# A two-layer hybrid trunk on one core: keys and queries stacked from parts in memory, and the modulation rows as quarters between the projection's units

## The chip, the cores and the metric

The kernel runs on one core of a Trainium2 chip, in one launch. The metric is the device time of that launch in microseconds, the median over runs. The engines are TensorE (PE; PEld are its weight loads), VectorE (DVE), ScalarE (ACT), GpSimd (POOL) and SyncE (SP), which mostly issues DMAs.

## The reference, cut to what matters

```python
for l in range(DEPTH):                                # two layers
    mod_l = split(silu(c) @ ada_w[l] + ada_b[l], 6)   # modulation rows, latent stream; mod_c for context
    hl, hc = modulate(rms_norm(xl, g[0]), mod_l[0], mod_l[1]), ...
    pc, pl = split(hc @ w_in[l]), split(hl @ w_in[l]) # one combined projection for four head groups
    diff attention | latent attention | gated linear attention (scan) | retention (scan)
    xl = xl + mod_l[2] * rms_norm(concat(four outputs) @ w_out[l], g[1])
    hl = modulate(rms_norm(xl, g[2]), mod_l[3], mod_l[4])
    xl = xl + mod_l[5] * rms_norm(swiglu(hl), g[3])   # and the same for xc where a layer follows
```

There are 1024 latent and 256 context tokens of width 1024. Differential attention has two softmax maps per head over queries and keys of 32 columns that are rotated by position; latent attention has one map per head over 96 columns. All is fp32; a product is made of three passes, high part by high part, high by low and low by high.

## The kernel before

The stages of a layer follow one another on all engines: `project`, `scan`, `stack`, `attend`, `finish`, `mix_out`, and then the feed-forward blocks. Between stages every engine signs a handover and waits for the four others.

**project.** TensorE works through a list of units, `UNITS[l]`: first features by blocks of 256 to 512 tokens (`FEATS`), then values by 128 tokens (`VALS`, 256 columns a unit, 50 of them in layer 0 and 46 in layer 1). A unit is 24 matmuls. Behind a unit stand its sides, `SIDES[l]`, short tasks of TensorE in a bank of their own with a copy by another engine: rotations (`perm`), gates, norms, the latent keys and values, and, among the values only, quarters of the modulation (`ada`) and their turn into columns (`turn`). A quarter is 128 columns of `ada_w`, 512 KB, which SP loads into the one buffer `P_ADA`; `load_ada` for the next quarter waits until TensorE has made the one before:

```python
def load_ada(l, j):
    if j:
        sp.wait_ge(sem("side_made"), SIDE_BASE[l] + side_index(l, "ada", j - 1) + 1)
    ...
    sp.dma_start(P_ADA, src[:, :, j % ADA_M * P:(j % ADA_M + 1) * P]).then_inc(sem("quarter_in"), 16)
```

Each layer's project has 20 quarters and 5 turns, one quarter behind every second value unit. Rotated features are added by POOL in `rotate` and written to memory (`qk_d` for the queries and keys of differential attention) through four slots `OS`. SP also loads the weights of later units (`load_item`, 512 KB for a feature, 1 MB for 256 value columns) and stores the values.

**scan** makes retention and gated linear attention; SP meanwhile brings queries, keys and values for attention from memory.

**stack** follows scan: ScalarE and VectorE split the differential queries and keys into a high and a low part; SP (16 DMAs) and copies then put three parts one under another on 96 partitions (`K_STACK`), so that one pass of TensorE makes a product; POOL copies the first tile's queries (`stage_queries`).

**attend** runs over query tiles, two of context (layer 0) and eight of latent tokens, twelve maps each; POOL copies the next tile's queries into `A_QM` and `Q_STACK` while a tile runs. SP stores each tile's outputs.

**finish** norms and gates the outputs in pairs of tiles: ScalarE squares, VectorE sums and scales, TensorE transposes, ScalarE and VectorE keep the two parts. Between tiles TensorE makes further modulation rows by chunks of 512 columns, 2 MB each: seven in layer 0, three in layer 1 (`modulate`, `turn_rows`; on ScalarE `keep_rows`, which stands behind `keep(i)` and ahead of the next pair's `square`).

Of the kernel before, what the change touches and what calls it, by code (L numbers as in the profile page):

```python
# [15 lines left out]
P = 128  # L16
# [8 lines left out]
NH = 4  # L25
# [59 lines left out]
def build(nc, t):  # L85

    ctx = ExitStack()
    with ctx:
# [10 lines left out]
        qk_d = nc.dram_tensor("qk_d", [4, P, N], F32).ap()  # L99
# [360 lines left out]

        def side_tasks(l):
# [46 lines left out]
        def staged(l):  # L508

            return [(l, x[0], x[1], x[2]) for x in SIDES[l]  # L510
                    if x[0] in ("keys", "vals", "nope") or x[0] == "perm" and x[1] not in GR_ROW]
# [63 lines left out]
        TMP = [[take(BANK) for _ in range(2)] for _ in range(2)]  # L575
        OS = [take(BANK) for _ in range(4)]
# [37 lines left out]
        SO = [take(NH * HD) for _ in range(4)]  # L614
        QDR = take(2, NT, P)
# [24 lines left out]
        A_QM = take(NH, P, parts=MQ)  # L640
# [3 lines left out]
        A_PT = [[take(NT, P) for _ in range(2)], [region(R_QKD + (2 + j) * N, NT, P) for j in range(2)]]  # L644
# [6 lines left out]
        K_STACK = [region_r(at, NH, N)[0:STACK] for at in (R_GR, R_GZ)]  # L651
        A_OUT = region(R_GZ + NH * N, NT, OUTS * HD)
        Q_AT = R_GZ + NH * N + NT * OUTS * HD
        Q_STACK = region_r(Q_AT, 2, NH, P)[0:STACK]
        Q_HI = Q_AT + 2 * NH * P
        assert Q_HI + 2 * N <= ARENA
        K_HI, K_LO = R_H, R_H + 2 * N
# [86 lines left out]
        def first_queries(l):  # L744

            return first_token(l, True), first_token(l, True) + P

# [17 lines left out]
        F_ADA = [take(KD, BANK) for _ in range(2)]  # L765
        F_ROWS = take(BANK)
# [4 lines left out]
        PREP_CHUNKS = NT // 2  # L771
        FIN_CHUNKS = (7, 3)
        prep_chunk = [ADA_FIRST // ADA_M, ADA_FIRST // ADA_M + PREP_CHUNKS + FIN_CHUNKS[0]]
        fin_chunk = [c + PREP_CHUNKS for c in prep_chunk]
        assert fin_chunk[1] + FIN_CHUNKS[1] == DEPTH * 6 * KD // ADA_M
        assert fin_chunk[0] + FIN_CHUNKS[0] >= 16
        fin_base = (0, NT)
        row_base = (0, FIN_CHUNKS[0])
        FIN_AFTER = ((0, 1, 3, 5, 7, 8, 9), (0, 2, 4))
# [7 lines left out]

        def chunks_after(l, i):
            return [c for c, at in enumerate(FIN_AFTER[l]) if at == i]
# [19 lines left out]
        def _(sp):  # L809
# [48 lines left out]
            def load_ada(l, j):  # L858
                if j:
                    sp.wait_ge(sem("side_made"), SIDE_BASE[l] + side_index(l, "ada", j - 1) + 1)  # L860
                src = t["ada_w"][prep_chunk[l] + j // ADA_M].rearrange("p (k n) -> p k n", k=KD)
                sp.dma_start(P_ADA, src[:, :, j % ADA_M * P:(j % ADA_M + 1) * P]).then_inc(sem("quarter_in"), 16)
# [4 lines left out]
            def project(l):  # L867
# [10 lines left out]
                for u in range(len(UNITS[l])):  # L878
# [13 lines left out]
            def scan(l):  # L892
# [15 lines left out]
                def bring(i):  # L908

                    if i < 2 * NH:  # L910
                        h, kr = i // 2, i % 2
                        dst = region(R_KM, 4, N)[HD:MQ, h, :] if kr else region(R_KM, 4, N)[0:HD, h, :]
                        src = kr_d if kr else kn_d[h // 2, h % 2 * HD:(h % 2 + 1) * HD, :]
                    elif i < 4 * NH:
                        h, qr = i // 2 - NH, i % 2
                        c0 = first_token(l, True)
                        dst = region(R_QM, 4, N)[HD:MQ, h, c0:N] if qr else region(R_QM, 4, N)[0:HD, h, c0:N]
                        src = qr_d[h * DK:(h + 1) * DK, c0:N] if qr else qn_d[h // 2, h % 2 * HD:(h % 2 + 1) * HD, c0:N]
                    elif i < 4 * NH + 4:
                        dst, src = region(R_QKD, 4, N)[:, i - 4 * NH, :], qk_d[i - 4 * NH]  # L920
                    else:
                        dst, src = region(R_VM, NT, 256), vm_d.rearrange("(t p) c -> p t c", p=P)
                    sp.dma_start(dst, src).then_inc(sem("brought"), 16)
                BRINGS = 4 * NH + 5
# [3 lines left out]
                for i in range(2 * NH, BRINGS):  # L928
                    bring(i)
# [6 lines left out]
                for r in rounds[4:]:  # L936
                    store(0, r)
                sp.wait_ge(sem("u_made"), base + 2 * NT)
                for i in range(2 * NH):
                    bring(i)  # L940
# [7 lines left out]
            def stack(l):  # L948
                sp.dma_start(region(R_VD, NT, 256), proj.rearrange("(t p) c -> p t c", p=P)[:, :, COL["dv"]:COL["dv"] + 256]
                             ).then_inc(sem("cols_in"), 16)  # L950
                sp.wait_ge(sem("qk_hi"), 3 * l + 2)
                for c in range(2):
                    for j in range(NH):
                        for part in (0, 2):
                            sp.dma_start(K_STACK[c][part * DK:(part + 1) * DK, j, :].bitcast(F32),
                                         region_r(K_HI, 2, N)[j * DK:(j + 1) * DK, c, :].bitcast(F32)).then_inc(sem("stack_in"), 16)
                sp.wait_ge(sem("cols_in"), 48 * l + 16)
                sp.wait_ge(sem("stack_in"), 16 * 4 * NH * (l + 1))
                handover("sp", sp)

            def attend(l):
                for a in att_loops(l):
                    with sp.Fori(0, a.count) as i:

                        sp.wait_ge(sem("att_kept"), a.heads(i, NH))
                        sp.dma_start(att.rearrange("(t p) c -> p t c", p=P)[:, a.first + i, :], A_OUT[:, a.first + i, :]
                                     ).then_inc(sem("att_out"), 16)
                    sp.wait_ge(sem("att_out"), 16 * (a.base + a.count))
                handover("sp", sp)

            def finish(l):
# [11 lines left out]
                def load_chunk(c):  # L983
                    if c >= 2:
                        sp.wait_ge(sem("rows_made"), row_base[l] + c - 1)
                    sp.dma_start(F_ADA[(row_base[l] + c) % 2].rearrange("p k n -> p (k n)"), t["ada_w"][fin_chunk[l] + c]
                                 ).then_inc(sem(f"ada_in{(row_base[l] + c) % 2}"), 16)
# [8 lines left out]
                for c in range(2):  # L996
                    load_chunk(c)
                for i in range(FIN_SLOTS, len(tiles)):
                    load_tile(i)
                for c in range(2, FIN_CHUNKS[l]):  # L1000
                    load_chunk(c)
# [45 lines left out]
            for l in range(DEPTH):  # L1047
                project(l)
                scan(l)
                stack(l)  # L1050
# [10 lines left out]
        def _(pe):  # L1061
# [73 lines left out]
            def project(l):  # L1135
# [6 lines left out]
                def side(s):  # L1142
# [37 lines left out]
                    elif kind == "ada":  # L1180
                        pe.wait_ge(sem("quarter_in"), 16 * (2 * NT * l + which + 1))
# [147 lines left out]
            def attend(l):  # L1329
                for a in att_loops(l):  # L1330
                    def scores(m, i, products, backs):
                        h, r = m // 3, m % 3
                        if m == 0:
# [1593 lines left out]
```

## Time and profile before

| | us |
|---|---|
| median of three runs | 3831.39 (3827.14 to 3834.98) |
| the profiled execution | 3840.04 |
| its span, first to last instruction | 3838.2 |
| busy in the span: TensorE, VectorE, ScalarE, GpSimd | 3463.9, 1681.7, 1541.0, 456.4 |
| mean granted TensorE clock | 0.938 of full |

The span is what the trace covers; the execution's own time is 1.8 us longer. A granted clock of 1.00 is TensorE's level of 2.4 GHz, 0.50 its level of 1.2 GHz.

### The profile page before, as it was taken

The page shows a single profiled execution, that of the slowest core. Times are in us where ns is not written, and L with a number is a line of the kernel's source. Part 1 is how long each engine was busy: PE and PEld are TensorE (multiplying, and loading weights), DVE is VectorE, ACT ScalarE, POOL GpSimd, SP SyncE. Part 2 cuts the span into 40 slices and gives each one's busy share as a digit, 9 for nine tenths or more (in the row PEclk, how much of TensorE's full clock was granted, in tenths as well). Part 3 has the DMA queues.
Part 4 walks back from the last instruction along what each step waited for, and adds up shares of the span by engine and source line. Part 5 has one row for each costly group of instructions (what it writes and reads, how often), then busy time and mean ns, then how long its engine had stood idle before and what let it go on. Part 6 is the DMA issues. An engine that isn't in the chain of part 4 may idle for free. (4 is left out here: it accounts for less than half of the span.)

```text
span 3838.2 us, 59519 instructions
## 1 busy us (share of the span) xinstructions
PE 3463.9 (90%) x22660; PEld 2934.1 (76%) x22660; DVE 1681.7 (44%) x2531; ACT 1541.0 (40%) x2455; POOL 456.4 (12%) x785
## 2 busy tenths in 40 slices
PE   6999987996699999999999899977994999999997
PEld 5878864775487878999999778965773778888886
DVE  4224135885443532553543334137885354324323
ACT  4232125886243432532532332136884433223322
POOL 0220023221101100100100121022211010000000
PEclk9999966998699999999999999968996999999999
DMA  6224341003413323433433414441003233234223
GB/s 213 51 70 131 113 127 47 9 5 119 158 61 134 118 85 104 156 117 129 154 124 106 110 59 129 121 133 42 8 8 143 85 137 98 87 99 142 93 93 104
DMA packets 218651, 385.87 MB, mean 101 GB/s; under 512 B 53825, under 2 KB 152065, under 8 KB 215809
## 3 DMA queue, kind: packets, MB, share of 16 engines
q1 hardware_dynamic: 202256, 326.69, 27.0%
q0 software_dynamic: 16240, 57.09, 4.1%
q8 instruction: 101, 1.65, 0.2%
q14 instruction: 54, 0.43, 0.0%
HBM read 322.18 MB, written 56.30 MB: 99 GB/s over the span
## 5 line engine op out<-in xcount | busy, mean ns | idle before, releaser
L1066 PE MATMUL psum<-part,part 128*128 128x512 f32 (+2 forms) x4304 | 1540.6, 358 | 66.6 <-DVE part L2101 57.4
L1067 PE MATMUL psum<-part,part 128*128 128x512 f32 (+2 forms) x4304 | 1512.6, 351 | 0.0
L1068 PE MATMUL psum<-part,part 128*128 128x512 f32 (+2 forms) x4304 | 1512.2, 351 | 0.0
L2101 DVE TENSOR_TENSOR part<-region,part 128x1024 fp32r<-128x1024 f32 (+4 forms) x466 | 566.8, 1218 | 1190.6 <-ACT part L1918 526.9
L1066 PEld LDWEIGHTS psum<-part,part 128*128 128x128 f32 x4304 | 819.4, 190 | 174.5 <-issue 83.0
L1067 PEld LDWEIGHTS psum<-part,part 128*128 128x128 f32 x4304 | 819.6, 190 | 86.6 <-issue 6.7
L1068 PEld LDWEIGHTS psum<-part,part 128*128 128x128 f32 x4304 | 818.9, 190 | 78.3
L1918 ACT CAST part<-region 128x1024 fp32r<-128x1024 f32 x220 | 231.0, 1050 | 449.1 <-PE psum L1068 439.1
L1825 ACT ACTIVATE region<-psum,region 128x1280 f32<-128x1280 f32 (+1 forms) x216 | 267.4, 1238 | 65.3 <-DVE region L2429 37.2
L1909 ACT CAST part<-region 128x1408 fp32r<-128x1408 f32 x80 | 109.9, 1373 | 380.9 <-DMA region<-in_ffn_out 266.4
L1834 ACT COPY region<-psum 128x512 f32<-128x512 f32 (+1 forms) x400 | 191.5, 516 | 98.2 <-PE psum L1369 89.7
L2429 DVE TENSOR_REDUCE region<-psum 128x1 f32<-128x1280 f32 (+1 forms) x152 | 200.3, 1319 | 52.1 <-PE psum L1352 52.0
L1352 PE MATMUL psum<-region,region 96*128 96x512 f32 (+1 forms) x400 | 166.0, 552 | 42.9 <-POOL region L2715 41.3
L2688 POOL CAST part<-part 32x128 fp32r (+1 forms) x432 | 138.3, 320 | 448.7 <-PE psum L1352 259.2
L1382 PE MATMUL psum<-region,region 128*64 128x128 f32 x2624 | 163.4, 279 | 30.2 <-ACT region L1825 29.4
L1369 PE MATMUL psum<-ident,region 128*128 128x128 f32 x1312 | 185.0, 278 | 3.6 <-DVE region L2441 2.9
L2790 POOL DMA_DIRECT2D region<-xdram x28 | 20.3, 728 | 1393.8 <-PE psum L1122 988.2
L1382 PEld LDWEIGHTS psum<-region,region 128*64 128x64 f32 x2624 | 145.0, 139 | 47.7 <-issue 41.4
L1369 PEld LDWEIGHTS psum<-ident,region 128*128 128x128 f32 x1312 | 154.9, 143 | 20.4 <-DVE region L2441 4.1
L1352 PEld LDWEIGHTS psum<-region,region 96*128 96x128 f32 x400 | 75.2, 204 | 110.2 <-issue 66.7
L1992 ACT CAST part<-region 128x512 fp32r<-128x512 f32 (+1 forms) x110 | 63.6, 578 | 210.0 <-DVE region L2612 210.0
L1352 PE MATMUL psum<-part,part 96*128 96x512 f32 (+1 forms) x400 | 120.0, 405 | 4.7 <-ACT region L1825 4.6
(213 smaller groups left out, 2888.5 us busy)
## 6 DMA issues: line engine op xcount, KB each, us to landing
region<-in_ffn_in SPq DMA_DIRECT2D x220, 512.0 KB, 3.3
region<-in_ffn_out SPq DMA_DIRECT2D x80, 704.0 KB, 4.0
region<-in_ada_w SPq DMA_DIRECT2D x14, 2048.0 KB, 14.4
region<-in_ada_w SPq DMA_DIRECT2D x40, 512.0 KB, 4.5
proj<-region SPq DMA_DIRECT2D x96, 128.0 KB, 2.9
region<-xdram POOLq DMA_DIRECT2D x20, 512.0 KB, 6.1
region<-in_w_out SPq DMA_DIRECT2D x16, 512.0 KB, 3.4
xdram<-region POOLq DMA_DIRECT2D x32, 256.0 KB, 2.5
```

Source lines behind the costliest of these rows:

```text
L1066: mm(out, a[0], b[0], start=start, stop=False)
L1067: mm(out, a[0], b[1], start=False, stop=False)
L1068: return mm(out, a[1], b[0], start=False, stop=stop)
L1352: last = mm(psum[:, at:at + w], q, k[:, c:c + w], start=True, stop=True)
L1369: last = nc.tensor.transpose(bank(a.bank(q, p))[:, (kt - first) * P:(kt - first + 1) * P], src[:, kt * P:(kt + 1) * P], ident[:])
L1382: last = mm(psum[(1 - w) * HD:(2 - w) * HD, at:at + P], v, A_PT[h % 2][w][:, kt, :], start=(kt == 0), stop=(kt == a.nk - 1), skip_group_ch ...
L1825: activation(out[:, 0:a.nk * P], psum[:, at:at + a.nk * P], ACT.Exp, bias=A_NM[:, m:m + 1], accum_out=A_L[:, m:m + 1]).then_inc(sem("exp_d ...
L1834: nc.scalar.copy(A_PT[h % 2][q % 2][:, first:end, :].rearrange("p a b -> p (a b)"), bank(a.bank(q, p), (end - first) * P)).then_inc(sem("p ...
L1918: nc.scalar.copy(region_r(WF[half][1], KD * P), region(WF[half][0], KD * P)).then_inc(sem(f"wf_hi{half}"), 1)
L2101: return v.tensor_tensor(lo, x, hi.bitcast(F32), ALU.subtract)
L2429: v.tensor_reduce(A_NM[:, m:m + 1], psum[:, at:at + a.nk * P], AX.X, ALU.max, negate=True).then_inc(sem("max_ready"), 1)
L2688: nc.gpsimd.tensor_copy(Q_STACK[part * DK:(part + 1) * DK, c, j, :], src.bitcast(F32))
```

## The change

The parts of the differential queries and keys are made in `project`: POOL adds the rotated sum, casts it to the high part and subtracts to get the low one, and writes both to memory (`hi_d`, `lo_d`), two slots and two DMAs for each rotation. `scan` loads the stacked keys straight from there with six DMAs, and the first tile's queries with ten more. The stage `stack` and its handover are gone. In `attend` SP loads the next tile's queries (ten DMAs a tile) in place of POOL's copies. The chunks of the modulation in `finish` are gone: all rows but the first four chunks are made as quarters in `project`, 48 with 12 turns in layer 0 and 32 with 8 in layer 1, spread from the feature units on, with at most three sides placed behind a unit. `P_ADA` stays the one buffer.

```diff
-        qk_d = nc.dram_tensor("qk_d", [4, P, N], F32).ap()
+        hi_d = nc.dram_tensor("hi_d", [4, P, N], F32).ap()
+        lo_d = nc.dram_tensor("lo_d", [4, P, N], F32).ap()
...
+        PREPARED = ((ADA_FIRST // ADA_M, 16), (16, DEPTH * 6 * KD // ADA_M))
+        SIDES_AT_ONCE = 3
+
+        def quarters(l):
+            return ADA_M * (PREPARED[l][1] - PREPARED[l][0])
...
-            for j in range(2 * NT):
-                out.append(("ada", j, 0, P, VAL_AT[l] + 3 + 2 * j))
+            columns = [256 if u[0] in VALS else u[3] for u in UNITS[l]]
+            first, last = GROUP_END[l], len(UNITS[l]) - 4
+            begin, end = sum(columns[:first]), sum(columns[:last])
+
+            def room_from(u):
+                while sum(x[4] == u for x in out) >= SIDES_AT_ONCE:
+                    u += 1
+                return u
+            at = first
+            for j in range(quarters(l)):
+                due = begin + (end - begin) * j / quarters(l)
+                while sum(columns[:at]) < due:
+                    at += 1
+                at = room_from(at)
+                out.append(("ada", j, 0, P, at))
+                at += 1
                 if j % ADA_M == ADA_M - 1:
-                    out.append(("turn", j // ADA_M, 0, 0, VAL_AT[l] + 5 + 2 * j))
+                    at = room_from(at + 1)
+                    out.append(("turn", j // ADA_M, 0, 0, at))
...
-        K_STACK = [region_r(at, NH, N)[0:STACK] for at in (R_GR, R_GZ)]
+        K_STACK = [region_r(at, NH, N)[0:STACK] for at in (R_QKD, R_QM)]
...
-                    for j in range(2 * NT - 1):
+                    for j in range(quarters(l) - 1):
                         if SIDES[l][side_index(l, "ada", j)][4] == u:
                             load_ada(l, j + 1)
...
+                def bring_stack(c):
+                    for part, src in enumerate((hi_d, lo_d, hi_d)):
+                        sp.dma_start(K_STACK[c][part * DK:(part + 1) * DK].bitcast(F32),
+                                     src[2 + c].rearrange("(j k) n -> k j n", j=NH)).then_inc(sem("brought"), 16)
...
                 for r in rounds[4:]:
                     store(0, r)
+                bring_values(R_VD, proj[:, COL["dv"]:COL["dv"] + 256])
+                first = att_loops(l)[0]
+                for c in range(2):
+                    stage_stack(first.first, c)
+                    stage_latent(first.first, c)
                 sp.wait_ge(sem("u_made"), base + 2 * NT)
...
-            def stack(l):
...
+            def stage_stack(tile, c):
+                for part, src in enumerate((hi_d, hi_d, lo_d)):
+                    sp.dma_start(Q_STACK[part * DK:(part + 1) * DK, c].bitcast(F32),
+                                 src[c].rearrange("(j k) (t i) -> k j t i", j=NH, i=P)[:, :, tile, :]
+                                 ).then_inc(sem(f"qd_staged{c}"), 16)
...
+            def stage_latent(tile, half):
...
+                    def stage(i):
+                        sp.wait_ge(sem("scored"), a.maps(i - 1, 4))
+                        stage_latent(a.first + i, 0)
+                        sp.wait_ge(sem("scored"), a.maps(i - 1, 6))
+                        stage_stack(a.first + i, 0)
+                        sp.wait_ge(sem("scored"), a.maps(i - 1, 10))
+                        stage_latent(a.first + i, 1)
+                        sp.wait_ge(sem("scored"), a.maps(i - 1, 12))
+                        stage_stack(a.first + i, 1)
+                    with sp.Fori(1, a.count) as i:
+                        stage(i)
+                        store(a, i - 1)
...
-                def load_chunk(c):
-                    if c >= 2:
-                        sp.wait_ge(sem("rows_made"), row_base[l] + c - 1)
...
-                def modulate(c):
...
-                def keep_rows(c):
...
-                def keep_columns(c):
...
+                    if which in QK_ROW:
+                        high, low = (region_r(OS_AT[j % 4], BANK)[:, 0:n] for j in (o, o + 1))
+                        nc.gpsimd.tensor_tensor(x1, x1, x2, ALU.add)
+                        pool.drain()
+                        nc.gpsimd.tensor_copy(high, x1)
+                        pool.drain()
+                        if o >= 3:
+                            pool.wait_ge(sem(f"slot_out{(o + 1) % 4}"), 16 * ((o + 1) // 4))
+                        nc.gpsimd.tensor_tensor(low, x1, high.bitcast(F32), ALU.subtract).then_inc(sem("tmp_used"), 1)
+                        pool.wait_ge(sem("tmp_used"), y + 1)
+                        stage_out(o, n, hi_d[QK_ROW[which]][:, a:a + n], high.bitcast(F32))
+                        stage_out(o + 1, n, lo_d[QK_ROW[which]][:, a:a + n], low.bitcast(F32))
+                        return
```

## Rows read from the trace of the kernel before

**Rows 1.** Windows of layer 0: busy us of each engine, granted clock, DMA share, GB/s.

```profile
core 0: us, PE busy (x) PEld busy (x) DVE busy (x) ACT busy (x) POOL busy (x), PEclk, DMA share, GB/s
304.00:449.00 145.00, 139.88 (x1349) 133.13 (x1348) 43.44 (x50) 28.83 (x62) 3.13 (x4) 0.99 0.45 133
...
592.30:632.50 40.20, 33.99 (x136) 20.62 (x137) 20.27 (x72) 19.86 (x72) 13.26 (x43) 0.50 0.02 8
632.50:928.00 295.50, 274.17 (x2336) 213.76 (x2336) 229.07 (x384) 226.68 (x416) 55.50 (x182) 0.98 0.02 7
928.00:1038.00 110.00, 44.39 (x248) 26.50 (x248) 54.00 (x109) 37.39 (x57) 20.01 (x20) 0.62 0.59 222
```

**Rows 2.** Timeline, scan's end to attention, both layers: start, length, engine, line, idle before.

```profile
573.86 0.40 ACT L1806 CAST part<-region 128x256 fp32r<-128x256 f32 x1 [1.97 <-SPq L188]
...
592.36 1.19 PE L1352 MATMUL psum<-region,region 96*128 96x256 f32 x2 [20.88 <-POOL region L2715]
...
2606.30 4.61 PE L1352 MATMUL psum<-region,region 96*128 96x512 f32 x6 [20.43 <-POOL region L2715]
```

**Rows 3.** Timeline, value units of layer 0: quarters L1079, unit matmuls L1067/L1068, load L862.

```profile
341.52 0.65 PE L1079 MATMUL psum<-region,sil 128*32 128x128 f32 x16 [1.22 <-DMA region<-in_ada_w]
...
342.32 0.28 PE L1067 MATMUL psum<-part,part 128*128 128x256 f32 x1
...
347.83 0.28 PE L1068 MATMUL psum<-part,part 128*128 128x256 f32 x1
348.04 0.65 PE L1079 MATMUL psum<-region,sil 128*32 128x128 f32 x16
...
348.75 0.56 SPq L862 DMA_DIRECT2D region<-in_ada_w  x1
...
361.08 0.65 PE L1079 MATMUL psum<-region,sil 128*32 128x128 f32 x16
...
368.40 0.65 PE L1079 MATMUL psum<-region,sil 128*32 128x128 f32 x16
```

**Rows 4.** DMA issues, layer 0: count, KB each, us to landing; then one behind weights.

```profile
region<-in_ada_w SPq DMA_DIRECT2D x19, 512.0 KB, 4.5
...
region<-in_ada_w SPq DMA_DIRECT2D x1, 512.0 KB, 7.8
```

**Rows 5.** Waits of TensorE in value units, layers 0 and 1: total, times, longest.

```profile
PE psum L1079 <- DMA region<-in_ada_w: 5.1, 3, 2.7
...
PE psum L1079 <- DMA region<-in_ada_w: 6.1, 3, 2.8
```

**Rows 6.** Layer 1, a wait for a quarter, the next quarter, the window between.

```profile
2447.74 0.65 PE L1079 MATMUL psum<-region,sil 128*32 128x128 f32 x16 [1.77 <-DMA region<-in_ada_w]
...
2455.75 0.65 PE L1079 MATMUL psum<-region,sil 128*32 128x128 f32 x16
...
2447.70:2451.70 4.00, 3.96 (x35) 3.79 (x36) 0.00 (x0) 0.00 (x0) 0.00 (x0) 0.71 0.37 102
```

**Rows 7.** Groups by line, POOL in layer 0's project: busy us, mean ns, idle before.

```profile
L2756 POOL TENSOR_TENSOR region<-region,region 128x384 f32<-128x384 f32 x12 | 13.4, 1120 | 49.3 <-DVE region L2205 49.2
L2742 POOL DMA_DIRECT2D qk_d<-region x12 | 6.7, 560 | 3.6 <-POOL region L2756 3.6
```

**Rows 8.** Timeline of finish, layer 0 and then layer 1.

```profile
965.31 2.00 ACT L1862 ACTIVATE region<-region 128x1024 f32<-128x1024 f32 x2
...
983.12 0.58 ACT L1878 COPY region<-psum 128x512 f32<-128x512 f32 x1 [4.02 <-PE psum L1079]
983.60 2.00 ACT L1862 ACTIVATE region<-region 128x1024 f32<-128x1024 f32 x2
...
1018.59 1.28 DVE L2101 TENSOR_TENSOR part<-psum,part 128x512 fp32r<-128x512 f32 x2
...
1031.71 0.24 DVE L2045 SCALAR_TENSOR_TENSOR mods<-mods,gains 128x8 f32<-128x8 f32 x2
...
2933.16 2.01 ACT L1862 ACTIVATE region<-region 128x1024 f32<-128x1024 f32 x2
...
2949.94 2.01 ACT L1862 ACTIVATE region<-region 128x1024 f32<-128x1024 f32 x2
```

More of the change, by code:

```diff
@@ L508, in staged @@
         def staged(l):
-            return [(l, x[0], x[1], x[2]) for x in SIDES[l]
-                    if x[0] in ("keys", "vals", "nope") or x[0] == "perm" and x[1] not in GR_ROW]
+            out = []
+            for x in SIDES[l]:
+                if x[0] in ("keys", "vals", "nope") or x[0] == "perm" and x[1] not in GR_ROW:
+                    out.append((l, x[0], x[1], x[2]))
+                    if x[1] in QK_ROW:
+                        out.append((l, "low", x[1], x[2]))
+            return out
         STAGED = staged(0) + staged(1)
@@ L575, in build @@
         TMP = [[take(BANK) for _ in range(2)] for _ in range(2)]
+        OS_AT = [_at[0] + i * BANK for i in range(4)]
         OS = [take(BANK) for _ in range(4)]
@@ L639, in build @@
         _at[0] = R_H
-        A_QM = take(NH, P, parts=MQ)
         A_PM = [take(N) for _ in range(2)]
@@ L643, in build @@
         A_PW = take(N)
-        A_PT = [[take(NT, P) for _ in range(2)], [region(R_QKD + (2 + j) * N, NT, P) for j in range(2)]]
+        A_PT = [[take(NT, P) for _ in range(2)], [region(R_GZ + j * N, NT, P) for j in range(2)]]
         A_OT = take(P)
@@ L927, in scan @@
                     load(0, part)
-                for i in range(2 * NH, BRINGS):
-                    bring(i)
+                for c in range(2):
+                    bring_stack(c)
+                bring_values(R_VM, vm_d)
                 for r in rounds[:4]:
@@ L946, in scan @@
                 handover("sp", sp)
-            def stack(l):
[L949 to L959, printed above, removed]
@@ new lines, in stage_latent, with store @@
+            def stage_latent(tile, half):
+                rows, pair = slice(half * 2 * DK, (half + 1) * 2 * DK), slice(2 * half, 2 * half + 2)
+                for dst, src in ((A_QM[0:HD, pair, :], qn_d[half]), (A_QM[HD:MQ, pair, :], qr_d[rows, :])):
+                    sp.dma_start(dst, src.rearrange("(h d) (t i) -> d h t i", h=2, i=P)[:, :, tile, :]
+                                 ).then_inc(sem(f"qm_staged{half}"), 16)
+            def attend(l):
+                loops = att_loops(l)
+                def store(a, i):
+                    sp.wait_ge(sem("att_kept"), a.heads(i, NH))
+                    sp.dma_start(att.rearrange("(t p) c -> p t c", p=P)[:, a.first + i, :], A_OUT[:, a.first + i, :]
+                                 ).then_inc(sem("att_out"), 16)
+                for a, after_a in zip(loops, loops[1:] + [None]):
+                    def stage(i):
[10 more added lines that the diff above has]
+                        store(a, i - 1)
+                    if after_a:
+                        stage(a.count)
+                    store(a, a.count - 1)
@@ L1180, in side @@
                     elif kind == "ada":
-                        pe.wait_ge(sem("quarter_in"), 16 * (2 * NT * l + which + 1))
+                        pe.wait_ge(sem("quarter_in"), 16 * (quarters(0) * l + which + 1))
                         last = modulation_rows(bank(b, P), P_ADA)
@@ L1516, in _ @@
                 scan(l)
-                handover("pe", pe)
                 attend(l)
@@ L2760, in rotate @@
                     else:
-                        stage_out(o, n, (qr_d if which == "qr" else qk_d[QK_ROW[which]])[:, a:a + n], OS[o % 4][:, 0:n])
+                        stage_out(o, n, qr_d[:, a:a + n], OS[o % 4][:, 0:n])
                 def store_side(s):
```

170 lines of the change are left out of this document (21 added, 149 removed).

## The prediction

> **What bounds the kernel now.** I read the windows by stage first, then the timeline at the stages that the change touches, and last the DMA issues and the waits for them. The windows [rows 1] show four kinds of stage. Between 304 and 449 us (the value units of layer 0's projection) TensorE is busy 139.9 of 145 us: what is put between its units there lengthens the stage one for one, unless it also makes it wait. From 632.5 to 928 (attention over latent tiles) it is busy 274 of 295.5 at 0.98 of the full 2.4 GHz, while POOL works only 55.5, so the staging copies there are cover, not path. From 928 to 1038 (finish) it is busy 44.4 of 110 us; there the stage is set by a chain of ScalarE, VectorE and TensorE steps that take turns. The fourth is the empty place between scan and attention: TensorE stands idle 20.88 us in layer 0 and 20.43 us in layer 1 before its first score matmul, released by POOL's copy [rows 2].
>
> **The schedule that the change writes.** The loop in `side_tasks` gives layer 0 48 quarters instead of 20, layer 1 32 instead of 20. I worked the positions out from its lines. In layer 0 a quarter falls due every 458 columns; a value unit counts 256. Thirteen quarters land among the feature units 16 to 39, the other 35 behind the value units 41, 42, 43, 45, 46, 47, 48, 50, 51, 52, 53 and so on to 85: after each turn the index stands one further, so the quarters catch up by sitting behind consecutive units. Counted out, 24 quarters of layer 0 stand one value unit behind the one before. In layer 1 six do (36, 37, 38, 41, 42, 43); later ones are two or three units apart. Before, all were two units apart. The counts rest on the diff alone, not on the trace.
>
> **Project, direct work.** Quarter to quarter, two value units and one quarter take 6.52 us (341.52 to 348.04); 46 matmul steps inside take 5.51 us, 0.12 each, so a unit of 24 is 2.88 and a quarter 6.52 - 5.75 = 0.77 us [rows 3]. A period that holds a turn too is 7.32 us (361.08 to 368.40), so a turn is 0.80. Added: layer 0 28 x 0.77 + 7 x 0.80 = 27.2; layer 1 12 x 0.77 + 3 x 0.80 = 11.6 us.
>
> **Project, the wait that it adds.** All quarters use one buffer, P_ADA: quarter j + 1 is asked for only when TensorE has used quarter j. SP issues it 0.71 us after quarter j's first matmul (348.04, 348.75) [rows 3]; landing takes 4.5 us, median of 19 [rows 4]; the first matmul follows about 0.1 us later. Two quarters can thus start no closer than 5.3 us. Two units apart they come every 6.52, so the load was hidden except behind a weight load, 5.1 us in all in layer 0 and 6.1 in layer 1 [rows 5]. One unit apart they could come every 2.88 + 0.77 = 3.65, so TensorE waits 5.3 - 3.65 = 1.65 us each time. Queued behind that wait are the next unit, and behind it the ScalarE and VectorE copies and the stores, so nothing else fills it. Layer 0: 23 x 1.65 + 0.8 (41 to 42 has a rotation between) = 38.8; layer 1: 6 x 1.65 = 9.9. Of the weight loads, in layer 0 the quarter's load now mostly runs ahead of them: I put 2.4 for 5.1, -2.7. In layer 1 the load for unit 42 goes out behind a 1 MB weight load, like the one that took 7.8 us [rows 4]: +3.9 with SP's delay, and the old 6.1 go. Sum of the waits: 36.1 and 7.7. The unknown is the landing time in denser traffic; I allow 0.3 us on the median, so 29 x 0.3 = 9 us either way.
>
> On this the Trainium skill says two things against the change. Its page "Trainium Kernel Development and Optimization" (Best Practices) asks for double buffers so that loads overlap compute; this change asks a single buffer for more. Its page "DMA: Bandwidth & Descriptors" (Anatomy of one DMA) gives about 2.0 us plus the bytes at 436 GB/s, which would make a quarter's load an estimated 3.2 us; the trace has 4.5, and that is used. By the page's figure each wait would be an estimated 0.35 us, and the net would be faster, which is rival C.
>
> **Clock in the waits.** After a wait of 1.22 us (ending at 341.52) the period stayed at 6.52, so the clock stayed at the full level [rows 3]; after one of 1.77 us (ending at 2447.74) the granted clock was 0.71 over the next 4 us, and the period grew to 8.01 [rows 6]. 1.65 lies between the two. A drop costs 1.5 us where the path is TensorE's, and less where the load sets the pace anyway. I put half of 30 waits at about 0.5: +8; bounds 0 and 30 x 1.5 = 45, the latter unlikely since a slower unit removes the next wait.
>
> **Project, the parts.** Each of the 12 rotations of the differential queries and keys per layer now costs POOL an add, a cast, a subtract and two DMA issues. From the add of 1.12 us (384 columns) and an issue of 0.56 [rows 7] that is at most 3 x 1.12 + 2 x 0.56 = 4.5 us against 1.7 before; the cast is not in the trace and lies between nothing and the add. A feature unit of 384 columns lasts 4.3 us (2.88 scaled by columns), one of 512 5.8, so POOL mostly has the time and I take 0; if a rotation is late, VectorE's buffer and then a side bank are, and TensorE waits: upper bound 12 x (4.5 - 4.3) and as much again for bunched units, 5 us a layer.
>
> **Scan and stack.** The stack stage goes, with its handover. Its casts, subtractions, 16 DMAs and POOL copies are replaced by six DMAs of keys out of memory at the start of scan, 100 us before use, and ten small DMAs for the first tile after retention's stores, in SP's wait for the gated part; both are covered. What is left between scan and attention is the last output store: TensorE's last matmul of scan ended at 592.36 - 20.88 = 571.48, and ScalarE's first stack instruction came 2.4 us later, at 573.86, released by SP [rows 2]. Attention can begin there: 20.88 - 2.45 + 20.43 - 2.45 = -36.4 us. Cover gone (keys late), it would be a few us less.
>
> **Attention.** SP stages a tile with ten DMAs while the tile before runs; the last can leave about a third of a tile (four of twelve maps) ahead, some 10 us, of which SP's issues take 5. I take 0. POOL's 432 casts go; they were hidden. Context tiles run at half clock throughout, 40.2 us [rows 1]. With a gap of 2.45 us the clock may still drop, since 1.77 did: I take 0, bound -18 (rival A).
>
> **Finish.** ScalarE copies a chunk's rows before it squares the next pair: at 983.12 after 4.02 us of waiting, so the squares start 4.5 us later than they could; the interval is 18.29 us (965.31 to 983.60) [rows 8]. Without chunks 13.8. Three such intervals: 13.5 us. At the end the last squares are at 1001.89 (965.31 + 2 x 18.29) and the last gain ends at 1031.95, 30.1 later; without chunks the subtraction that ends at 1019.87 (18.0 later) is followed by eight transposes at half clock (1.94), two casts, one subtraction and the gains, some 23.5: another 6.6. Layer 0: -20.1. In layer 1 the chunk follows one tile of a pair, the full interval is 16.78 (2933.16 to 2949.94): 3.0, and 1.5 for the start: -4.5.
>
> **Sum.** 27.2 + 11.6 + 36.1 + 7.7 + 8 - 36.4 - 20.1 - 4.5 = +29.6 us. The profiled execution took 3840.04 us for its span of 3838.2, 8.6 above the median 3831.4 of the runs shown; the difference carries over to the median: 3861 us, slower.
>
> **Rivals.** A: attention starts at full clock, since the gap is 2.45 instead of 20.9 us. For: scan's end held the full clock at much lower load; against: 1.77 us sufficed for a drop. TensorE's 34 busy us in the context tiles would halve and ScalarE and VectorE, 20 each, set the pace [rows 1]: I estimate 8 of the 40.2 us, and 5 us at the first latent head of each layer: -18, net +12, 3843. B: the value units run at half clock much of the time: +25 more, 3886. For: 30 waits at the size of the edge; against: with TensorE busy 3.96 of those 4 us at 2447.7 the half level filled only 2.3 of them (0.71) [rows 6]. C, the other side: loads land early, so the waits fade. A wait is the landing time less 2.85 us, 29 of them, and the drops go with it: the net is zero at a landing of 3.75 us, and faster by what a measurement can tell below 3.5. At 3.2 the waits are 10 instead of 48, with no drops: net -16, 3815. Against: the median of 19 is 4.5 [rows 4]. D: SP's ten DMAs come late for a tile: 3 us in each of 17 tiles, 3912; only if SP stands behind its store more than a third of a tile. E: as forecast, but scan's end waits for the new loads, giving back 10 us: 3871.
>
> **Numbers.** Forecast 0.55 (own range 3845 to 3877), A 0.15, B 0.12, C 0.07, D 0.05, E 0.06. The measurement tells about 0.2%, 7.7 us, from no change: faster is C and a little of A, 0.10; within 0.2% the rest of A's low half and the forecast's tail, 0.12; slower 0.78. The range 3836 to 3888 leaves out C, D, the low third of A and the top of B.
>
> **What would show it.** Right: TensorE waits for the modulation weights' DMA some 45 us in layer 0's project, in steps of about 1.6 us; quarters 5.3 us apart in the value units; no idle of 20 us before attention, one of 2.5; intervals of 13.8 us in finish. Wrong: quarters 3.7 us apart (C); context tiles at full clock (A); score matmuls waiting for DMA inside attention (D).

## The result and the profile after

The changed kernel takes 3869.28 us, the median of 4 runs (3868.31 to 3869.82); the kernel before took 3833.18 beside it (4 runs, 3827.14 to 3839.76). The ratio is 1.0094, with a 95% interval from 1.0076 to 1.0111: slower. The forecast was 3861, the range 3836 to 3888. The profiled span grew from 3838.2 to 3868.0, by 29.8 us; the forecast sum was +29.6.

A table by stage shows where the time went. Each mark is the start of the first instruction of its kind on TensorE in the two traces: the first transpose of scan, the first score matmul, the first transpose of finish, the first matmul of the stage behind finish.

| stretch | before, us | after, us | difference | forecast |
|---|---|---|---|---|
| layer 0, up to the end of project | 474.2 | 544.0 | +69.8 | 27.2 + 36.1 + most of 8 |
| layer 0, scan and stack | 118.2 | 99.5 | -18.7 | -18.4 |
| layer 0, attention | 363.1 | 360.9 | -2.2 | 0 |
| layer 0, finish | 82.5 | 61.3 | -21.2 | -20.1 |
| from there to the end of layer 1's project | 1460.1 | 1483.2 | +23.1 | 11.6 + 7.7 + the rest of 8 |
| layer 1, scan and stack | 108.2 | 90.9 | -17.3 | -18.0 |
| layer 1, attention | 319.7 | 321.0 | +1.3 | 0 |
| layer 1, finish | 52.4 | 47.5 | -4.9 | -4.5 |

The timeline of the changed kernel in the value units of layer 0 shows the pace of the quarters (L1096 here, L1079 before) and of their loads (L872 on SP's queue):

```profile
402.87 0.64 PE L1096 MATMUL psum<-region,sil 128*32 128x128 f32 x16 [1.65 <-DMA region<-in_ada_w]
...
403.56 0.55 SPq L872 DMA_DIRECT2D region<-in_ada_w  x1
...
408.29 0.64 PE L1096 MATMUL psum<-region,sil 128*32 128x128 f32 x16 [1.72 <-DMA region<-in_ada_w]
...
408.98 0.55 SPq L872 DMA_DIRECT2D region<-in_ada_w  x1
...
417.09 0.65 PE L1096 MATMUL psum<-region,sil 128*32 128x128 f32 x16
```

Quarter, issue 0.69 us later, next quarter 4.73 us behind the issue: 5.42 us where two quarters stand one unit apart. All 24 such periods of the stage lie between 5.04 and 5.73 us; in [rows 3] a period was 6.52, but for two units. The DMA issues of the stretch 330 to 530 us give the landing, and the waits of TensorE in layer 0's project and then in the whole span give the sum (total, times, longest):

```profile
region<-in_ada_w SPq DMA_DIRECT2D x33, 512.0 KB, 4.4
```
```profile
PE psum L1096 <- DMA region<-in_ada_w: 32.0, 20, 2.0
PE psum L1096 <- DVE region L2188: 3.8, 1, 3.8
PE psum L1171 <- DVE region L2180: 3.3, 2, 2.4
PE psum L1186 <- DVE region L2180: 3.1, 2, 1.8
...
PE psum L1103 <- ACT region L1661: 1.1, 1, 1.1
```
```profile
PE psum L1096 <- DMA region<-in_ada_w: 42.3, 26, 3.0
```

Against 5.1 and 6.1 us in [rows 5] this is the wait that the prediction named. The other lines are waits for VectorE and ScalarE. Layer 1's project has them too (first fence, the changed kernel); ahead of the change they were shorter in both layers (second fence, layer 0 and then layer 1):

```profile
PE psum L1096 <- DMA region<-in_ada_w: 10.2, 6, 3.0
PE psum L1171 <- DVE region L2180: 4.0, 3, 2.4
PE psum L1096 <- DVE region L2188: 3.8, 1, 3.8
PE psum L1186 <- DVE region L2180: 3.1, 2, 1.8
```
```profile
PE psum L1179 <- DVE region L2213: 4.6, 3, 2.9
PE psum L1154 <- DVE region L2205: 2.9, 2, 2.4
...
PE psum L1154 <- DVE region L2205: 2.9, 2, 2.4
PE psum L1179 <- DVE region L2213: 2.3, 1, 2.3
```

All together, TensorE waits for these two engines 13.9 us in layer 0's project and 14.0 in layer 1's, against 8.2 and 5.9 before: 14 us that the forecast did not have. The windows that answer to [rows 1] (project from 310 us to its end, then the context tiles; columns as there):

```profile
310.00:544.00 234.00, 198.71 (x1899) 183.65 (x1897) 51.60 (x67) 41.20 (x92) 14.05 (x20) 0.96 0.46 135
643.40:684.00 40.60, 32.39 (x138) 19.38 (x139) 19.92 (x72) 19.77 (x72) 0.00 (x0) 0.60 0.14 43
```

In project TensorE is now busy 198.7 of 234 us, where it had been busy 139.9 of 145. The second window reaches 1.7 us into the latent tiles, whose first score matmul starts at 682.32 (632.50 before): the context tiles take 38.8 us, 40.1 before. The gap ahead of attention and the squares of finish, by the timeline, answer to [rows 2] and [rows 8]:

```profile
643.52 0.70 PE L1369 MATMUL psum<-region,region 96*128 96x256 f32 x2 [2.32 <-SPq L189]
...
2639.79 4.63 PE L1369 MATMUL psum<-region,region 96*128 96x512 f32 x6 [2.32 <-SPq L189]
```
```profile
1009.07 2.02 ACT L1847 ACTIVATE region<-region 128x1024 f32<-128x1024 f32 x2
...
1022.74 2.02 ACT L1847 ACTIVATE region<-region 128x1024 f32<-128x1024 f32 x2
...
1036.42 2.01 ACT L1847 ACTIVATE region<-region 128x1024 f32<-128x1024 f32 x2
```

TensorE stands 2.32 us, not 20.9 and 20.4, and SP, behind scan's last store, lets it go. The squares are 13.67 us apart, 18.29 before.

### The profile page after: what moved, and what is told of

The parts are those of the page before. It is cut to its first block and busy times, and to the rows that moved or that the text cites. A ratio compares the mean times of both kernels' runs of the same rounds, so it can differ in the third digit from the quotient of the medians.

```text
span 3868.0 us, 59809 instructions
## 1 busy us (share of the span) xinstructions
PE 3477.8 (90%) x23140; PEld 2953.6 (76%) x23140; DVE 1662.6 (43%) x2517; ACT 1525.6 (39%) x2471; POOL 356.0 (9%) x401
## 3 DMA queue, kind: packets, MB, share of 16 engines
q8 instruction: 105, 1.72, 0.2%
## 5 line engine op out<-in xcount | busy, mean ns | idle before, releaser
L2076 DVE TENSOR_TENSOR part<-region,part 128x1024 fp32r<-128x1024 f32 (+4 forms) x460 | 555.4, 1209 | 1179.7 <-ACT part L1894 528.5
L1386 PE MATMUL psum<-ident,region 128*128 128x128 f32 x1312 | 184.5, 278 | 4.7 <-DVE region L2400 4.0
L1430 PE MATMUL psum<-ident,region 128*128 128x128 f32 x144 | 34.4, 423 | 109.2 <-DVE part L2076 55.8
L1369 PEld LDWEIGHTS psum<-region,region 96*128 96x128 f32 x400 | 74.7, 202 | 74.1 <-issue 66.8
L1642 ACT COPY region<-psum 128x256 f32<-128x256 f32 x48 | 17.9, 372 | 285.1 <-PE psum L1085 285.1
```

The source lines that it names most:

```text
L1369: last = mm(psum[:, at:at + w], q, k[:, c:c + w], start=True, stop=True)
L1386: last = nc.tensor.transpose(bank(a.bank(q, p))[:, (kt - first) * P:(kt - first + 1) * P], src[:, kt * P:(kt + 1) * P], ident[:])
L2076: return v.tensor_tensor(lo, x, hi.bitcast(F32), ALU.subtract)
```

## The experiments

**The two halves of the change, apart.** The first kernel keeps the stacked parts and goes back to 20 quarters and to the chunks in finish; the second keeps the quarters and goes back to the stack stage. The lines are of the first, against the changed kernel.

```diff
+        PREPARED = ((ADA_FIRST // ADA_M, ADA_FIRST // ADA_M + NT // 2),
+                    (ADA_FIRST // ADA_M + NT // 2 + 7, ADA_FIRST // ADA_M + NT + 7))
...
+            for j in range(2 * NT):
+                out.append(("ada", j, 0, P, VAL_AT[l] + 3 + 2 * j))
```

> Only the stacked parts from the projection; quarters (20 in each layer's project) and chunks in finish as in the kernel before. Theory (the terms of the sum add up): the stack's -36.4 alone, so 3797 by the median 3833 of the kernel before, 3789 to 3805; TensorE idle before attention 2.3 us in each layer. Rival (the six DMAs, the ten for the first tile and POOL's parts cost the project and the end of scan something): less than 25 us faster, 3808 or more.

> Only the quarters: 48 and 32 of them in project, none of the chunks in finish, with the stack stage of the kernel before. Theory (the terms add up, and the slowdown is all in the quarters): 27.2 + 36.1 + 11.6 + 7.7 + 8 - 20.1 - 4.5 = +66, so 3899 by the median 3833, 3887 to 3911. Rival (part of layer 0's +69.8 in project comes from POOL's parts, which keep TensorE waiting for the rotations): +50 or less, 3883 or below.

Measured: the stack alone 3800.04 us, ratio to the kernel before 0.9923 (0.9904 to 0.9943); the quarters alone 3902.62, ratio 1.0188 (1.0169 to 1.0208). With the kernel before at 3833.39 these are -33.4 and +69.2, together +35.8; the whole change measured +36.1. The halves add up, and the loss is all in the quarters. Waits of TensorE up to the end of layer 0's project, the stack alone and then the quarters alone:

```profile
PE psum L1204 <- DVE region L2223: 5.6, 3, 3.9
PE psum L1104 <- DMA region<-in_ada_w: 5.2, 3, 2.3
PE psum L1179 <- DVE region L2215: 2.9, 2, 2.4
```
```profile
PE psum L1078 <- DMA region<-in_ada_w: 33.1, 21, 2.3
PE psum L1078 <- DVE region L2185: 3.8, 1, 3.8
PE psum L1153 <- DVE region L2177: 3.6, 2, 2.4
PE psum L1168 <- DVE region L2177: 3.1, 2, 1.8
...
PE psum L1085 <- ACT region L1645: 1.1, 1, 1.1
```

With the parts alone, the waits are within 1 us of the kernel before (5.1 for the DMA, 4.6 and 2.9 for VectorE there), and project takes 334.8 us from its first gate matmul to its end, 335.0 before: POOL's casts and subtractions cost the path nothing that shows. With the quarters alone both new things are there: the waits for the load, and some 6 us of waits for VectorE and ScalarE. The latter come with the quarters, without any parts; as I read the code beside the rows, quarters among the feature units take side banks that the rotations and latent sums need; no run tests that reading. I had not priced these waits.

**A second buffer.** The schedule stays; behind the value units every other quarter goes to two halves of 512 columns that the latents have left. Cut to the two places and to what a load waits for:

```diff
+        def load_after(l, j):
+            return j - 2 if j >= paired_from(l) else j - 1
...
+        P_HALVES = [x.rearrange("p (k c) -> p k c", c=P) for x in (ZG_A, ZG[1][1])]
...
```

> The changed kernel, with a second place for a quarter behind the value units (two halves of 512 columns, loaded by two DMAs), so that a quarter's load runs while the quarter before it still waits for its turn. Schedule, parts and stack stay. Theory (the single buffer sets a pace of 5.3 us): value-unit quarters come 3.7 us apart instead of 5.04 to 5.73, the waits of TensorE for the modulation weights fall from 42.3 us to under 8, and with them go the drops of the clock behind them; the time falls from 3869 by 35 to 50, to 3819 to 3834. Rival (the project is long because of the added work and the denser traffic, and the waits only show where the same time is spent): under 15 us come back, 3854 or more.

Measured: 3819.42 us, 49.9 below the changed kernel and 0.9967 (0.9955 to 0.998) of the kernel before. Timeline, waits in layer 0's project, and the window from 310 us to its end:

```profile
366.81 0.65 PE L1112 MATMUL psum<-region,sil 128*32 128x128 f32 x16
...
370.45 0.65 PE L1112 MATMUL psum<-region,sil 128*32 128x128 f32 x16
...
374.09 0.65 PE L1112 MATMUL psum<-region,sil 128*32 128x128 f32 x16
```
```profile
PE psum L1112 <- DVE region L2206: 3.8, 1, 3.8
...
PE psum L1112 <- DMA region<-in_ada_w: 3.1, 2, 1.8
```
```profile
310.00:504.90 194.90, 188.21 (x1889) 174.14 (x1887) 50.56 (x67) 40.31 (x91) 12.46 (x18) 1.00 0.55 161
```

The period is 3.64 us, one unit and one quarter (forecast 3.65), and project ends at 504.9 us instead of 544.0. In the whole span the waits for the modulation weights are 7.2 us. The traffic grew (161 instead of 135 GB/s) and did no harm, so the rival of "dense traffic" falls. From its first gate matmul to its end, layer 0's project takes 368.5 us instead of 405.8. Of the 37.3 us, 28.9 are waits (32.0 to 3.1) and 8.7 are TensorE's busy time (357.3 to 348.6): the granted clock of the window is 1.00 instead of 0.96. Against the kernel before (335.0) 33.5 us are left: 29.3 of TensorE's busy time (319.3 there), 6.0 of waits for VectorE and ScalarE, less 2.0 of old waits for the DMA. Half of these quarters also come by two DMAs; what that does with the single buffer is measured below.

**What the clock costs.** Ten throwaway matmuls fill most of a wait, so that TensorE stands idle for less time, while the loads keep their pace.

```diff
+                        u = SIDES[l][s][4]
+                        if u > VAL_AT[l] and SIDES[l][side_index(l, "ada", which - 1)][4] == u - 1:
+                            for k in range(10):
+                                mm(bank(b)[:, 256:512], h[0][:, 0, 0:P], h[0][:, 0, 0:256], start=True, stop=True)
                         pe.wait_ge(sem("quarter_in"), 16 * (quarters(0) * l + which + 1))
```

> The changed kernel, with ten throwaway matmuls of 256 columns (about 1.2 us) on TensorE ahead of the wait of each quarter that stands one value unit after the one before; they write to columns of the quarter's bank that nobody reads. The pace of the loads stays, but TensorE has little pause in which its clock could fall. Theory (the load sets the pace, a slow unit only takes the place of the next wait, so the drops of the clock cost the path at most 1.5 us each in the few periods that hold a turn): quarters stay 5.0 to 5.4 us apart, the waits for the modulation weights fall to about 15 us, and the time stays within 8 us of 3869. Rival (the drops cost the path what they add to TensorE's busy time, 10 us in layer 0): 3859 or less. A second rival (the filler lengthens the periods, since the slack isn't there): over 3877.

Measured: 3866.54 us, ratio 1.0096 (1.0077 to 1.0114) to the kernel before, where the changed kernel had 1.0094. Two quarters, the waits of the whole span, and the window of layer 0:

```profile
447.71 0.64 PE L1096 MATMUL psum<-region,sil 128*32 128x128 f32 x16 [0.48 <-DMA region<-in_ada_w]
...
452.75 0.64 PE L1096 MATMUL psum<-region,sil 128*32 128x128 f32 x16
```
```profile
PE psum L1096 <- DMA region<-in_ada_w: 10.0, 21, 2.6
```
```profile
310.00:540.00 230.00, 219.82 (x2139) 204.59 (x2137) 51.75 (x68) 40.99 (x93) 13.87 (x21) 1.00 0.47 137
```

The granted clock of the window is 1.00, the waits are 10 us instead of 42, and the time is the same within its interval; project of layer 0 is 4 us shorter (539.9). This is the clearest lesson of the case: waits can be made to vanish from the profile without a gain. The load sets the pace, and whether TensorE spends the rest of the period waiting, running slowly or doing throwaway work made no difference that the time shows. The slow busy time and the missing waits are for the most part one cost, not two.

**The landing.** Three kernels change how the quarter's bytes come in, with the single buffer; each is cut to the load.

```diff
-                sp.dma_start(P_ADA, src[:, :, j % ADA_M * P:(j % ADA_M + 1) * P]).then_inc(sem("quarter_in"), 16)
+                sp.dma_start(P_ADA[:, 0:4], src[:, 0:4, j % ADA_M * P:(j % ADA_M + 1) * P]).then_inc(sem("quarter_in"), 16)
...
```

> The changed kernel, whose quarter loads bring only half of the bytes (256 KB; the second half of a quarter's matmuls reads the first half's weights again, so the modulation rows of the quarters are not the reference's). Same count of matmuls, loads, waits and buffers. Theory (a wait is landing plus 0.8 us of issue and start, less the 3.65 us of a unit and a quarter): every 0.1 us by which the landing falls below 4.45 takes 0.1 us from each of some 29 waits; at a landing of 3.8 the waits fall from 42 to about 23 and the time by some 20, at 3.2 to about 6 and the time by some 38: 3830 to 3850. Rival (a wait is fixed by the issue and the completion and hardly by the bytes): landing stays over 4.2 us and the time within 8 us of 3869.

```diff
+                for k in (0, KD // 2):
+                    sp.dma_start(P_ADA[:, k:k + KD // 2], src[:, k:k + KD // 2, j % ADA_M * P:(j % ADA_M + 1) * P]
+                                 ).then_inc(sem("quarter_in"), 16)
...
```

> The changed kernel, each quarter loaded into its single buffer by two DMAs of 256 KB instead of one of 512 KB. Theory (the landing grows with the bytes of one DMA, and the two run side by side): the last of the two is issued 0.6 us later and lands in 3.4 us as the halves did with two buffers, 4.0 us in all; each of some 29 waits shrinks by 0.45 us, and some drops of the clock go: 3845 to 3860. Rival (the queue's bytes set the landing, however they are cut): the second issue is added, 5.0 us, and the time grows to 3880 or more.

```diff
+                src = t["ada_w"][PREPARED[l][0] + j // ADA_M].rearrange("p (q k n) -> p q k n", q=ADA_M, k=KD)
+                sp.dma_start(P_ADA, src[:, j % ADA_M]).then_inc(sem("quarter_in"), 16)
...
```

> The changed kernel, with the modulation weights of all chunks but the first four laid out in memory so that a quarter is 4 KB in one piece in each partition, where it was eight pieces of 512 bytes; same bytes, buffer, schedule and matmuls. Theory (the wait is landing plus 0.8 us less 3.65 us, and a landing of 4.5 us comes from the short pieces: in the profile after the change the 512 KB loads of the feed-forward weights, which lie in one piece, land in 3.4): landing near 3.4 to 3.6, waits of TensorE for the modulation weights down from 42 to 12 to 20 us, and the time down by 25 to 38, to 3831 to 3844. Rival (the landing is set by the traffic of the value units, their stores and weights): over 4.2 us, and within 8 us of 3869.

Measured: half of the bytes 3831.16 us, two DMAs 3858.79, one piece a partition 3858.17. DMA issues from 330 to 530 us, half of the bytes, two DMAs, one piece:

```profile
region<-in_ada_w SPq DMA_DIRECT2D x33, 256.0 KB, 3.1
```
```profile
region<-in_ada_w SPq DMA_DIRECT2D x68, 256.0 KB, 3.3
```
```profile
region<-in_ada_w SPq DMA_DIRECT2D x33, 512.0 KB, 4.1
```

Waits of the whole span, in the same order:

```profile
PE psum L1096 <- DMA region<-in_ada_w: 12.2, 21, 3.6
```
```profile
PE psum L1098 <- DMA region<-in_ada_w: 37.8, 28, 3.5
```
```profile
PE psum L1096 <- DMA region<-in_ada_w: 38.0, 29, 2.9
```

Half of the bytes land 1.3 us sooner, and the time falls by 38.1 us; 29 times 1.3 is 37.7. The mean of layer 0's 24 periods that are one unit long falls from 5.32 to 4.08 us: the period follows the landing one for one, as the formula "landing plus 0.8 less 3.65" has it for the wait.

The other two gain little, and how much is uncertain by the times: beside them the kernel before took 3830.89 and 3837.96 us, so the ratios to it are 1.0077 (1.0060 to 1.0093) and 1.0059 (1.0039 to 1.0080), where the changed kernel had 1.0094 (1.0076 to 1.0111). The traces are clearer: the same periods are 5.02 and 4.99 us in the mean, 0.3 less, and the two projects together are 5.7 and 8.3 us shorter. For two DMAs the time lies within the expectation but near its upper end. The third theory failed: with 4 KB pieces the landing falls by 0.3 us, not by 1.0. SP's issue falls too, from 0.55 to 0.33 us, and most periods lie between 4.6 and 5.1 us. So the short pieces explain a third of the distance to the 3.4 us of the feed-forward weights.

The changed kernel's trace holds a part of the rest. The load issued at 408.98, with no other issue of SP beside it, landed in 4.0 us; the one at 403.56, with a value store of 128 KB issued at 404.16, in 4.6; and three among the feature units, ahead of all value stores (169.7 to 204.3 us), in 4.0. The stores that share the stage thus go with some 0.4 us. That is read from rows and was not tested, and what is left stays open.

**A better place for the chunks.** The prediction said that in finish the chunk costs time because ScalarE copies its rows ahead of the next squares. This kernel takes the stack alone and moves that copy behind them, but for chunks that another follows at once and those of the last tiles.

```diff
+                        if (c + 1 < FIN_CHUNKS[l] and FIN_AFTER[l][c + 1] == i + 1) or i >= len(fin_tiles(l)) - 4:
+                            keep_rows(c)
+                        else:
+                            later.append(c)
...
                     for i in pair:
                         square(i)
+                    while later:
+                        keep_rows(later.pop(0))
                     roots(pair)
```

> The stack part alone, the chunks still in finish, but ScalarE copies a chunk's rows only after it has squared the next pair, where no other chunk follows at once. Theory (in finish the stage is set by the chain of the three engines, and the chunk costs time only because its copy stands ahead of the squares, not because TensorE is short): the interval of 18.29 us between squares shrinks to about 13.8, three times in layer 0 and once, by 3.0, in layer 1: 16.5 us less than the stack part alone (3800), 3784, 3776 to 3792; faster than both kernels. Rival (the chunk's matmuls themselves set the interval): within 5 us of 3800.

Measured: 3784.97 us, ratio 0.988 (0.9863 to 0.9896) to the kernel before, the fastest of all. Its squares, and the copies of rows behind them, in layer 0 and then in layer 1:

```profile
940.60 2.02 ACT L1873 ACTIVATE region<-region 128x1024 f32<-128x1024 f32 x2
...
942.50 0.59 ACT L1889 COPY region<-psum 128x512 f32<-128x512 f32 x1
...
954.29 2.02 ACT L1873 ACTIVATE region<-region 128x1024 f32<-128x1024 f32 x2
...
958.43 0.58 ACT L1889 COPY region<-psum 128x512 f32<-128x512 f32 x1 [2.12 <-PE psum L1104]
...
967.98 2.02 ACT L1873 ACTIVATE region<-region 128x1024 f32<-128x1024 f32 x2
...
2883.73 2.01 ACT L1873 ACTIVATE region<-region 128x1024 f32<-128x1024 f32 x2
...
2900.33 2.01 ACT L1873 ACTIVATE region<-region 128x1024 f32<-128x1024 f32 x2
2902.24 0.58 ACT L1889 COPY region<-psum 128x512 f32<-128x512 f32 x1
```

In layer 0 the interval is 13.69 us with the chunk still there, so there the theory holds: from the first transpose of finish to the first matmul behind it, as in the table, the stage takes 74.7 us, 84.2 with the stack alone. In layer 1 it failed: the copy is moved (2902.24), but the interval stays at 16.60 us, 16.78 before, and the stage takes 51.8 us for 52.3. There the chunk stands between the two tiles of a pair: TensorE turns the rows of the chunk before and makes this one from 2893.31 to 2898.24, and only then transposes the second tile, whose casts ScalarE makes 5.81 us behind those of the first (5.94 with the stack alone). There the rows speak for the rival, that the chunk's matmuls set the interval; no run moved them.

Finish thus gave 10.0 us in the traces. The medians of the two kernels differ by 15.1, but they were taken beside kernels before of 3833.39 and 3830.89 us; what the other 5 us are is not shown. Of the 26.1 us that moving the chunks out of finish brought (21.2 and 4.9), some 10 were to be had without moving them; the price of moving them was some 40 us of direct work in project, and the waits on top.

## Why the prediction was right

**The schedule and the wait.** The counts held: quarters stand behind units 41, 42, 43, 45 and so on, and come 5.04 to 5.73 us apart where 5.3 was said, with a landing of 4.4 for 4.5. The second buffer shows that the single buffer is the cause, and half of the bytes that its size is the landing. The total came out smaller. In layer 0 the counted waits are 32.0 us for 41.2 (38.8 and 2.4 behind weight loads): behind four of the longest, of 1.91 to 2.03 us, TensorE ran slowly and so had no wait at the next quarter, which had been counted at 1.65 each, 6.6 in all; and the 2.4 did not come, since all 20 waits stand between quarters one unit apart. In layer 1 they are 10.2 us for 13.8. Over the old waits that is 26.9 and 4.1 us where 36.1 and 7.7 were forecast.

**The direct work.** 27.2 and 11.6 us were taken from [rows 3]; with two buffers TensorE is busy 29.3 and 10.9 us longer in the two projects than before. The term holds.

**The clock.** The mechanism was named (1.65 us lies between a wait without a drop and one with), and it happened: 0.96 in the window. The price was wrong in kind. TensorE's busy time in the two projects is 9.4 us longer than with two buffers, near the +8, but the +8 was added to the waits, while five of these waits, some 8 us, are missing behind slow units. What a drop costs the path is little. The filler's project of layer 0 is 4 us shorter. Of these, 1.5 are one drop that fell into a period with a turn: 8.80 us from 408.29 to 417.09, where a full clock gives 7.31. Another 2.4 lie in the periods of one unit, 5.22 us for 5.32 in the mean, and for these no cause is shown.

**The side banks.** The term that was missing: TensorE's waits for VectorE and ScalarE in project grew by 5.7 us in layer 0 and by 8.1 in layer 1. The prediction put at 0, up to 5 a layer, what a late rotation of POOL's would cost; the stack alone shows that POOL's parts cost nothing, and the quarters alone have these waits.

**Luck in the sum.** The sum of 29.6 us met the difference of the spans, 29.8, because two errors cancel. Waits and clock were put at 51.8 us and took 40.4, and the side banks took 13.8 that were put at nothing.

**Stack, attention, finish.** -36.4 was forecast and -36.0 read by the table (-33.4 for the stack alone, by medians); the gap is 2.32 us for 2.45. Attention changed by -2.2 and +1.3 us. Finish gave 21.2 and 4.9 for 20.1 and 4.5, with intervals of 13.67 for 13.8. The cause given for it, ScalarE's copy ahead of the squares, is shown for layer 0's intervals alone; in layer 1 the interval of 16.8 us stays when the copy is moved.

**The sum against the median.** The spans differ by 29.8 us, the medians by 36.1. The profiled execution of the kernel before was 8.6 us above the median of its first three runs and 6.9 above that of four, 3833.18; that of the changed kernel, 3869.82, lay 0.5 above its own. The step "the difference carries over to the median" cost 6.3 of the 8 us between 3861 and 3869, and the median of the kernel before, 1.8 us higher with the fourth run, the rest.

**The rivals.** A came in a small part: the context tiles ran at a granted clock of 0.60 instead of 0.50 and took 38.8 us instead of 40.1, 1.3 of the 8 that a full clock throughout was estimated to give; the full clock did not come. B did not come: the clock in project is 0.96. C did not come with this load, but half of the bytes test its arithmetic: at a landing of 3.1 the kernel ties with the one before (ratio 0.9997, 0.9987 to 1.0007), where the prediction put the net near there at -16. That -16 had no drops of the clock in it, and no side banks; with their 14 us it comes to -2, and the medians give -2.2 (the two profiled executions -9.6, for the reason just told). D and E left no trace: attention waits for SP 4.6 us in all, which are the two gaps ahead of it, and the stretch of scan and stack shortened as forecast. D's price also counts a tile too many: 16 tiles are staged inside attention, not 17.

The Trainium skill's page "DMA: Bandwidth & Descriptors" (Anatomy of one DMA) has its fit for loads that GpSimd issues, which the prediction did not say; the quarters are issued on SyncE's queue. By that fit a load of 512 KB would take an estimated 3.2 us. Here 512 KB landed in 4.4 us and 256 KB in 3.1, so 256 KB more cost 1.3 us, some 200 GB/s where the page has 436, and what doesn't grow with the bytes is an estimated 1.8 us, near the page's 2.0. The Trainium skill's page "Trainium Kernel Development and Optimization" (Best Practices) asks for double buffers; the run with two buffers agrees, with 49.9 us.

## What to carry to other kernels

A single buffer has a shortest period: use, issue, landing, start (here 5.3 us). Work that is put in oftener than that costs the difference each time, and TensorE's own duration per piece does not show it. When a load sets the pace, read the period and not the wait: waits can turn into slow busy time or be filled with other work at no change of the time. Before moving work out of a chain, look at whether only one step of it (a copy queued ahead of the next pair's first step) is in the way; here moving that step alone gave 10 us in finish and put no work elsewhere, and it did nothing where TensorE's matmuls parted a pair. When a forecast sum is met, compare its terms one by one: here two errors of 11 and 14 us cancelled.

## What was not expected of the hardware

- The clock did not follow the length of the wait alone. In the changed kernel, behind waits of 1.75 us (ending at 338.55) and 1.77 (456.68) the next period, with a turn, was 7.31 us, the full clock's; behind one of 1.72 (408.29) it was 8.80, and the granted clock was 0.68 of the full 2.4 GHz from 408 to 412 us, so for part of that time at the lower level, 1.2 GHz. Behind a wait of 1.91 (446.07) the granted clock was 0.62 over the next 4 us; with pieces of 4 KB, behind one of 1.92 (ending at 418.28), it stayed at 1.00.
- A load of 512 KB in pieces of 4 KB a partition landed in 4.1 us, in pieces of 512 bytes in 4.4; its issue on SP's queue took 0.33 us instead of 0.55.
- Two loads of 256 KB side by side, the second issued some 0.4 us behind the first, landed in 3.3 us each, one alone in 3.1.
